# Latent attention on Trainium2: splitting queries and keys with tokens on partitions, and turning them by transposing DMAs

## The chip, the cores and the metric

One core of a Trainium2 chip runs the whole program. The metric is the device time of one execution in microseconds.

## The reference

Two layers work on 512 tokens of width 1024, all in float32. The first is multi-head latent attention with 16 heads, the second a sparse attention that the change doesn't touch. Cut to what matters of the first:

```python
def mla_mixer(h, pos, w_in, g_cq, w_uq, g_ckv, w_ukv, g_q, g_k, w_out):
    ...
    q = (rms_norm(c_q, g_cq) @ w_uq).reshape(B, S, MLA_HEADS, MLA_QK)
    kv = (rms_norm(c_kv, g_ckv) @ w_ukv).reshape(B, S, MLA_HEADS, MLA_NOPE + MLA_V)
    k_nope, v = kv[..., :MLA_NOPE], kv[..., MLA_NOPE:]
    k_pe = jnp.broadcast_to(k_pe[:, :, None, :], (B, S, MLA_HEADS, MLA_ROPE))
    k = jnp.concatenate([k_pe, k_nope], axis=-1)
    q = rope(rms_norm(q, g_q), pos, MLA_ROPE)
    k = rope(rms_norm(k, g_k), pos, MLA_ROPE)
    o = causal_block_attention(q, k, v, MLA_QK ** -0.5)
    o = o.reshape(B, S, MLA_HEADS * MLA_V) * jax.nn.silu(z)
    return o @ w_out
```

A query or key has 192 elements: 64 that are rotated (rope) and 128 plain ones (nope). A value has 128.

## The kernel before, in words

Five engines run programs of their own, each in order, and meet only by semaphores. Products of float32 are made as three products of a high and a low half (`mm3`, L95).

The stage of the change makes the scores and the values of the latent layer, head by head. Its unit is a slot `s`: head `s // 4`, query tile `i = s % 4` of 128 tokens, which sees `i + 1` key tiles. Each engine has a function `step(s)` that lists its work of a slot, and `slots` (L1086) calls it for s from -8 (`KV0`) to 65, so the order on each engine is written out by hand and work for later slots is mixed in:

- PE (L1285): the scores of slot s (five matmuls, L1236), `turn` of key tile s + 4 (four fp32 transposes, L1217), the kv projection of tile s + 8 (L1198), in slots with i = 1 the values of the head before (L1273), the transposes of the probabilities of slot s - 1 (L1252), and in even slots from -2 to 52 the q projection (L1179) of a tile of two heads. The q projection uses bank 4 alone and waits until DVE has scaled the tile before (`q_scaled`); the kv projection soon uses bank 5 alone and waits until ACT has copied the tile before (`kv_out`).
- ACT (L1688): squares of q (`q_stats`, L1632, in odd slots), the high half of the turned tile (`high`, L1656), squares and copy of kv (`kv_stats`, L1642), in slots with i = 2 the high half of kv weights and in every second slot with i = 0 of q weights (L1624, L1616), probabilities and z from PSUM (L1671, L1676), the exponential (L1663).
- DVE (L2343): the row maximum (L2307), the scaled plain key (`scale_k`, L2287), in slots with i = 3 probabilities, the scaled query (`scale_q`, L2262), the low halves of the turned tile (`low`, L2295, three subtractions), the gate, the sum's reciprocal, low halves of weights.
- POOL (L2013): in slots with i = 0 or 1 a scaling of z (L2006), in odd slots the key factors and the scaled rotary key (`k_factors_of`, L1969), then the rotation of the query tile made in the slot before (`rotate`, L1983), in even slots the factor of the new query tile (`q_factor`, L1962), which waits for the squares that ACT makes in the slot after.
- SP (L1057): loads of weights, each when its buffer is free.

`turn` takes a float32 query row of 256 elements (`qn`: rotary part twice, then plain) and a key row of the same form (`kn`), and transposes each in two pieces of 128 columns into a PSUM bank. `high` and `low` then make float16 halves of them in `qkT_hi` and `qkT_lo`, which `scores` reads. A turned tile is used by the scores four slots later.

Of the kernel before, what the change touches and what calls it, by code (L numbers as in the profile page):

```python
# [24 lines left out]
P = 128  # L25
# [18 lines left out]
QRING = 6  # L44
WIDE = 2 * ROPE + NOPE
# [56 lines left out]
def trunk(nc, x, positions, inv_freq, norm_g, mla_w_in, mla_g_cq, mla_w_uq, mla_g_ckv, mla_w_ukv,  # L102
          mla_g_q, mla_g_k, mla_w_out, nsa_w_in, nsa_g_q, nsa_g_k, nsa_pe_k, nsa_w1_k, nsa_w2_k,
          nsa_pe_v, nsa_w1_v, nsa_w2_v, nsa_w_out, out):
    with ExitStack() as whole:
# [48 lines left out]
        LATENT_GAINS = 2 * GAIN_POWER + GAIN_SUM  # L154
        GAIN_STEPS = 2 * LATENT_GAINS
# [17 lines left out]
        with ExitStack() as layer:  # L173
            z_sb = at_slab("z_sb", 0, [P, NT, ZZ])
            with ExitStack() as ctx:
# [16 lines left out]
                qn = place("qn", 22 * KB, [P, QRING, 2, WIDE])  # L192
# [25 lines left out]
                qkT_hi = [place(f"qkT_hi{a}", (54 + 8 * a) * KB, [P, 4, SEQ], F16) for a in range(2)]  # L218
                qkT_lo = [place(f"qkT_lo{a}", (70 - 4 * a) * KB, [P, 3, SEQ], F16) for a in range(2)]
                kn = place("kn", 86 * KB, [P, QRING, WIDE])  # L220
                rot = place("rotq", 92 * KB, [P, 4, 2, HALF0])
                sq_junk = place("sq_junk", 93 * KB, [P, 2 * QK + NOPE])
                below = [place(f"below{a}", (58 + 2 * a) * KB, [P, SEQ]) for a in range(2)]
# [32 lines left out]
                x_bank = [bank[6], bank[7]]  # L256
# [4 lines left out]
                kv_done, k_squares, kv_out, k_factors, k_scaled, k_rotated = (sem(n) for n in (  # L261
                    "kv_done", "k_squares", "kv_out", "k_factors", "k_scaled", "k_rotated"))
                x_free = sem("x_free")
                x_done, x_hi = sem("x_done"), sem("x_hi")
# [4 lines left out]
                SLOTS0, KV0, T0 = H * NT, -8, -4  # L269
# [5 lines left out]
                x_tile = lambda s: s - T0 if 0 <= s - T0 < SLOTS0 else None  # L275
# [699 lines left out]
                def _(sp):  # L975
# [87 lines left out]
                    for g in range(1, NM):  # L1063
# [28 lines left out]
                def _(pe):  # L1092
# [124 lines left out]
                    def turn(m):  # L1217

                        n, t = m // NT, m % NT
                        mq = n // 2 * NT + t  # L1220
                        pe.wait_ge(q_rotated, mq + 1)
                        pe.wait_ge(k_rotated, m // 2 + 1)
                        pe.wait_ge(k_scaled, m + 1)
                        if m == 1:
                            pe.wait_ge(z_sum, Z_STEPS * NZ)
                        if m > 1:
                            pe.wait_ge(x_free, m - 1)
                        dst = x_bank[m % 2]
                        q, k = qn[:, mq % QRING, n % 2, :], kn[:, m % QRING, :]
                        for part, src in enumerate((q, k)):  # L1230
                            nc.tensor.transpose(dst[:, 2 * part * P:(2 * part + 1) * P], src[:, 2 * ROPE:WIDE], ident[:, :])  # L1231
                            last = nc.tensor.transpose(dst[:, (2 * part + 1) * P:(2 * part + 2) * P],  # L1232
                                                       src[:, 0:2 * ROPE], ident[:, :])
                        last.then_inc(x_done, 1)

                    def scores(s):  # L1236
                        a, i = s // NT % 2, s % NT
                        pe.wait_ge(x_free, s + 1)
                        if s == 0:
                            pe.wait_ge(q_scaled, NT)  # L1240
                        if s == 1:
                            pe.wait_ge(kv_out, 2 * NT)
                        if s > 1:
                            pe.wait_ge(max_done, s - 1)
                        tok, keys = slice(i * P, (i + 1) * P), slice(0, (i + 1) * P)
                        hi, lo = qkT_hi[a], qkT_lo[a]
                        dst = score_bank[i % 2][:, keys]
                        mm3(nc, dst, (hi[:, 0, tok], lo[:, 0, tok]), (hi[:, 2, keys], lo[:, 1, keys]), start=True, stop=False)
                        nc.tensor.matmul(dst, hi[:, 1, tok], hi[:, 3, keys], start=False, stop=False)
                        nc.tensor.matmul(dst, hi[:, 1, tok], lo[:, 2, keys], start=False, stop=True).then_inc(s_done, 1)  # L1250
# [258 lines left out]
                def _(act):  # L1509
# [132 lines left out]
                    def kv_stats(m):  # L1642
# [4 lines left out]
                        if m >= NT:  # L1647
                            act.wait_ge(k_scaled, m - NT + 1)
# [7 lines left out]
                    def high(m):  # L1656
                        act.wait_ge(x_done, m + 1)
                        t = m % NT
                        nc.scalar.activation(qkT_hi[m // NT % 2][:, :, t * P:(t + 1) * P],  # L1659
                                             x_bank[m % 2][:, :].rearrange("p (a t) -> p a t", a=4),  # L1660
                                             ACT.Copy).then_inc(x_hi, 1)
# [26 lines left out]
                    def step(s):  # L1688
                        if q_tile(s - 1):
                            q_stats(q_tile(s - 1))  # L1690
                        if x_tile(s) is not None:
                            high(x_tile(s))
# [14 lines left out]
                        if s == T0:  # L1707
                            z_leave(NB - 1)
                        if s == T0 + 1:
# [189 lines left out]
                def _(pool):  # L1899
# [58 lines left out]
                    pool.wait_ge(z_used, NB - 5)  # L1958
                    nc.gpsimd.memset(qkT_lo[0][ROPE:P, 2, :], 0.0)
                    o.link(nc.gpsimd.memset(qkT_lo[1][ROPE:P, 2, :], 0.0))  # L1960
# [8 lines left out]
                    def k_factors_of(m):  # L1969
# [8 lines left out]
                        nc.gpsimd.tensor_tensor(kn[:, m % QRING:m % QRING + 2, 0:2 * ROPE].rearrange("p m (c d) -> p m c d", c=2),  # L1978
# [4 lines left out]
                    def rotate(m):  # L1983
# [3 lines left out]
                        q = qn[:, m % QRING, :, :]  # L1987
                        halves = q[:, :, ROPE:2 * ROPE].rearrange("p h (c d) -> p h c d", c=2)
                        both = lambda d0: q[:, :, 0:2 * ROPE].rearrange("p h (c d) -> p h c d", c=2)[:, :, :, d0:d0 + HALF0]
                        twice = lambda r: rot[:, r].unsqueeze(2).to_broadcast([P, 2, 2, HALF0])  # L1990
# [5 lines left out]
                        nc.gpsimd.tensor_tensor(both(0), twice(0), twice(3), ALU.subtract)  # L1996
                        nc.gpsimd.tensor_tensor(both(HALF0), twice(1), twice(2), ALU.add).then_inc(q_rotated, 1)
# [15 lines left out]
                    def step(s):  # L2013
                        if s >= NT and s % NT < 2:
                            scale_z(s // NT - 1, s % NT)
                        if k_tile(s) is not None and s % 2:
# [51 lines left out]
                def _(dve):  # L2068
# [193 lines left out]
                    def scale_q(m):  # L2262

                        dve.wait_ge(q_factors, m + 1)
                        for c in range(2):
                            last = nc.vector.scalar_tensor_tensor(qn[:, m % QRING, c, ROPE:WIDE], q_of(m)[:, c * QK:(c + 1) * QK],
# [3 lines left out]
                    def rotate(m):  # L2270

                        dve.wait_ge(q_scaled, m + 1)
                        q = qn[:, m % QRING, :, :]
                        x1, x2 = q[:, :, ROPE:ROPE + HALF0], q[:, :, ROPE + HALF0:2 * ROPE]
                        both = lambda d0: q[:, :, 0:2 * ROPE].rearrange("p h (c d) -> p h c d", c=2)[:, :, :, d0:d0 + HALF0]
# [311 lines left out]
```

## Time and profile before

| | us |
|---|---|
| median of 3 runs | 868.58 (868.13 to 869.23) |
| the profiled execution | 868.95 |
| its span, first to last instruction | 867.2 |
| PE busy | 848.3 (98%) |
| DVE busy | 562.8 (65%) |
| ACT busy | 502.0 (58%) |
| POOL busy | 485.5 (56%) |

The granted TensorE clock is full in the whole span. PE, DVE, ACT and POOL are TensorE, VectorE, ScalarE and GpSimd; SP issues DMAs. Busy time counts the instructions' own durations; those of pipelined matmuls overlap, so the distance of their starts, and not their duration, says what one costs. An engine at 98% bounds the kernel, and idle time of the others costs nothing as long as nobody waits for them.

### The profile page before, as it was taken

Reading aid. Unit: us, or ns where it says so; the run is one execution under the profiler, and the core shown is the slowest. Engines: PE = TensorE matmul, PEld = TensorE weight load, DVE = VectorE, ACT = ScalarE, POOL = GpSimd, SP = SyncE. Lnnn points to the kernel's source line nnn. Section 1 sums busy time; section 2 is a strip of 40 time slices with the busy share of each in tenths; the row PEclk is TensorE's granted clock in tenths of the full one; section 3 lists DMA queues with packets and bytes.
Section 4 is the critical chain, followed back from the end, with each engine's and each line's share of the span. In section 5 each row is a group of like instructions: output and inputs, shape, how many; then the busy total and the mean of one; then the engine's idle time right before and its main releaser. Section 6 shows DMA issues by size and latency. Waiting matters only on the chain.

```text
span 867.2 us, 16773 instructions
## 1 busy us (share of the span) xinstructions
PE 848.3 (98%) x6041; PEld 709.4 (82%) x6041; DVE 562.8 (65%) x1607; ACT 502.0 (58%) x1151; POOL 485.5 (56%) x627
## 2 busy tenths in 40 slices
PE   6999999999999999999999999999999999999998
PEld 6999998888888888778888888778887677777786
DVE  5899988887878787653111113278689688888521
ACT  6456667887877778652134223434443789898610
POOL 2000407876767686343347424366675699999731
PEclk9999999999999999999999999999999999999999
DMA  6433322111111101122227222222233100100011
GB/s 217 131 98 98 98 79 77 39 52 51 43 28 37 53 14 50 49 97 97 96 93 134 93 92 65 80 97 74 79 97 97 50 3 2 51 3 2 2 49 49
DMA packets 39324, 58.93 MB, mean 68 GB/s; under 512 B 8757, under 2 KB 22346, under 8 KB 39242
## 3 DMA queue, kind: packets, MB, share of 16 engines
q1 hardware_dynamic: 39200, 57.85, 21.4%
q8 instruction: 49, 0.80, 0.4%
q14 instruction: 33, 0.27, 0.1%
q10 hardware_dynamic: 42, 0.01, 0.0%
HBM read 55.63 MB, written 2.10 MB: 67 GB/s over the span
## 4 chain that ended last, share of the span: by engine, by line
PE 85%; DVE 8%; ACT 3%; issue 2%; POOL 1%; DMA 0%; ACTq 0%; DVEq 0%; POOLq 0%
PE bank L97 19%; PE bank L99 18%; PE bank L98 18%; PE bank L1280 4%; DVE w_lo L2180 2%; PE bank L502 2%; PE bank L484 2%; PE bank L1263 2%; PE bank L511 2%; PE bank L503 2%; PE bank L1231 1%; PE bank L1232 1%; PE bank L591 1%; PE bank L592 1%; PE bank L590 1%
## 5 line engine op out<-in xcount | busy, mean ns | idle before, releaser
L2003 POOL TENSOR_TENSOR w_lo<-w_raw,w_hi 128x2048 fp32r<-128x2048 f32 (+1 forms) x26 | 118.4, 4554 | 124.0 <-ACT w_hi L1728 123.9
L97 PE MATMUL bank<-w_hi,h_hi 128*128 128x512 f32 (+3 forms) x472 | 171.4, 363 | 1.7 <-DVE h_lo L2100 1.0
L99 PE MATMUL bank<-w_hi,h_lo 128*128 128x512 f32 (+3 forms) x472 | 166.8, 353 | 0.0
L98 PE MATMUL bank<-w_lo,h_hi 128*128 128x512 f32 (+3 forms) x472 | 166.8, 353 | 0.0
L1728 ACT ACTIVATE w_hi<-w_raw 128x2048 fp32r<-128x2048 f32 (+1 forms) x26 | 49.2, 1893 | 94.0 <-PE bank L99 94.0
L97 PEld LDWEIGHTS bank<-w_hi,h_hi 128*128 128x128 f32 x472 | 88.7, 188 | 15.1 <-issue 3.4
L99 PEld LDWEIGHTS bank<-w_hi,h_lo 128*128 128x128 f32 x472 | 88.7, 188 | 11.5
L98 PEld LDWEIGHTS bank<-w_lo,h_hi 128*128 128x128 f32 x472 | 88.9, 188 | 10.1
L789 POOL TENSOR_TENSOR p<-kvr,p 128x512 f16<-128x512 f32 (+1 forms) x96 | 88.5, 942 | 10.1 <-ACT p L705 9.9
L97 PE MATMUL bank<-w_hi,o_hi 128*128 128x512 f32 x192 | 77.2, 402 | 0.8 <-DVE o_lo L2340 0.8
L99 PE MATMUL bank<-w_hi,o_lo 128*128 128x512 f32 x192 | 75.8, 395 | 0.0
L98 PE MATMUL bank<-w_lo,o_hi 128*128 128x512 f32 x192 | 75.8, 395 | 0.0
L97 PE MATMUL bank<-w_hi,c_hi 128*128 128x256 f32 (+1 forms) x224 | 75.6, 337 | 0.0
L98 PE MATMUL bank<-w_lo,c_hi 128*128 128x256 f32 (+1 forms) x224 | 68.3, 305 | 0.0
L99 PE MATMUL bank<-w_hi,c_lo 128*128 128x256 f32 (+1 forms) x224 | 68.3, 305 | 0.0
L702 ACT ACTIVATE kvr<-bank,g_cols 128x512 f32<-128x512 f32 (+1 forms) x96 | 60.6, 632 | 7.5 <-PE bank L518 7.5
L839 DVE CUSTOM_DVE_ANT_0 scored<-bank,band 128x128 f32<-128x128 f32 (+3 forms) x128 | 56.1, 483 | 10.3 <-PE bank L484 10.3
L705 ACT ACTIVATE p<-bank,g_cols 128x512 f16<-128x512 f32 (+1 forms) x96 | 60.8, 633 | 0.0
L2313 DVE CUSTOM_DVE_ANT_0 below<-bank,band,g_cols 128x128 f32<-128x128 f32 (+1 forms) x64 | 34.4, 538 | 23.3 <-PE bank L1250 23.0
L1659 ACT ACTIVATE qkT_hi<-bank 128x512 f16<-128x512 f32 x64 | 38.3, 598 | 12.6 <-PE bank L1232 12.5
L97 PEld LDWEIGHTS bank<-w_hi,o_hi 128*128 128x128 f32 x192 | 36.1, 188 | 9.1 <-POOL w_lo L2003 1.0
L97 PEld LDWEIGHTS bank<-w_hi,c_hi 128*128 128x128 f32 x224 | 42.2, 188 | 1.3
(367 smaller groups left out, 2440.9 us busy)
## 6 DMA issues: line engine op xcount, KB each, us to landing
w_raw<-in_nsa_w_in SPq DMA_DIRECT2D x10, 1024.0 KB, 5.0
w_raw<-in_mla_w_in SPq DMA_DIRECT2D x8, 1024.0 KB, 5.2
w_raw<-in_mla_w_out SPq DMA_DIRECT2D x8, 1024.0 KB, 5.0
w_raw<-in_nsa_w_in SPq DMA_DIRECT2D x8, 984.0 KB, 5.0
w_raw<-in_nsa_w_out SPq DMA_DIRECT2D x4, 1024.0 KB, 5.1
w_raw<-in_mla_w_uq SPq DMA_DIRECT2D x7, 576.0 KB, 4.2
w_raw<-in_mla_w_ukv SPq DMA_DIRECT2D x15, 256.0 KB, 2.7
w_raw<-in_mla_w_in SPq DMA_DIRECT2D x4, 704.0 KB, 5.7
```

Of the source, the lines that this page charges most:

```text
L97: nc.tensor.matmul(out, a[0], b[0], start=start, stop=False)
L98: nc.tensor.matmul(out, a[0], b[1], start=False, stop=False)
L99: return nc.tensor.matmul(out, a[1], b[0], start=False, stop=stop)
L702: nc.scalar.activation(p32(k, u), src, ACT.Exp, scale=score_scale[:, 0:1])
L705: nc.scalar.activation(piece_of(p1, n, u), src, ACT.Exp, scale=score_scale[:, 0:1]).then_inc(exp_done, 1)
L789: nc.gpsimd.tensor_tensor(piece_of(p2, n, u), p32(k, u), piece_of(p1, n, u), ALU.subtract).then_inc(sub_done, 1)
L839: last = nc.vector.tensor_tensor_reduce(scored[k % 2][:, w * keys:(w + 1) * keys], first_bank(k)[:, w * keys:(w + 1) * keys], band[:, SEQ ...
L1280: last = nc.tensor.matmul(o_bank[:, j * P:SEQ], kv_sb[:, h % 4 * NT + j, NOPE:WKV], probT[h % 2][:, j * ROW + j * P:j * ROW + SEQ], start= ...
L1659: nc.scalar.activation(qkT_hi[m // NT % 2][:, :, t * P:(t + 1) * P], x_bank[m % 2][:, :].rearrange("p (a t) -> p a t", a=4), ACT.Copy).the ...
L1728: nc.scalar.activation(w_hi[g % 2][:, :, 0:width], w_raw[g % 2][:, :, 0:width], ACT.Copy).then_inc(m_hi, 1)
L2003: nc.gpsimd.tensor_tensor(w_lo[g % 2][:, :, 0:width], w_raw[g % 2][:, :, 0:width], w_hi[g % 2][:, :, 0:width].bitcast(F32), ALU.subtract). ...
L2313: nc.vector.tensor_tensor_reduce(below[i % 2][:, 0:keys], score_bank[i % 2][:, 0:keys], band[:, SEQ - keys:SEQ], score_scale[:, 1:2], -LEA ...
```

## The change

Queries and keys are split into float16 halves while tokens are still on partitions, and the halves are transposed by DMAs straight into the layout that the scores read. The new rows are `q16` (384 columns: low rotary, high rotary, high plain, low plain) and `k16` (512: high plain, low plain, high rotary twice, low rotary with zeros ahead).

- PE loses `turn` in every slot. The scores wait for the DMAs of their tile.
- SP issues two transposing DMAs a tile, `turn(s + 4)`, once DVE has made the low halves, the head two before has been scored, and the turn before the last has landed. Loads of weights follow in the same queue behind the turn.
- ACT loses `high`. At the start of a slot's step it makes the high half of the plain key of tile s + 6 (`key_high`, waits for POOL's rotary key) and, in even slots, of the query tile projected two slots before (`query_high`, waits for POOL's or DVE's rotation).
- DVE loses `scale_k` and `low`, and makes `key_low` (two operations) and `query_low` (two, in even slots) after them.
- POOL writes the rotary key as float16 into `k16`, after the DMAs of its last use, and the rotated query once in place of twice, 64 columns a result.
- The norm's weight of the plain key part is multiplied into the query's, one operation on DVE in an earlier stage.
- The query ring shrinks from 6 to 3 tiles (`Q32`); `q16` holds 6, `k16` 3 pairs. POOL's two memsets become three, for the zeros of `k16`, and wait for later products. The load of `mid_piece(1)` stands inside SP's loop. A table load of ACT and one leave of z keep their slots.

SP:

```diff
+                    def turn(m):
+                        n, t = m // NT, m % NT
+                        mq, tok = n // 2 * NT + t, slice(t * P, (t + 1) * P)
+                        if m >= 2:
+                            all_landed(sp, m - 2)
+                        if n >= 2:
+                            sp.wait_ge(s_done, NT * (n - 1))
+                        sp.wait_ge(x_lo, q_pieces[mq])
+                        sp.dma_start_transpose(qkT[n % 2][:, 0:3, tok], q16[:, mq % Q16, n % 2, :]).then_inc(x_landed[m % 2], 16)
+                        sp.wait_ge(x_lo, k_pieces[m])
+                        sp.dma_start_transpose(qkT[n % 2][:, 3:7, tok], k16_of(m)).then_inc(x_landed[m % 2], 16)
...
                     for s in range(KV0, SLOTS0):
-                        if (k_weights(s) or 0) > 1:
-                            load_kv(k_weights(s))
-                        if (q_weights(s) or 0) > 1:
-                            load_q(q_weights(s))
+                        if s == SLOTS0 - 12:
+                            mid_piece(1)
+                        if 0 <= s + AHEAD < SLOTS0:
+                            turn(s + AHEAD)
+                        if (k_weights(s + 4) or 0) > 1:
+                            load_kv(k_weights(s + 4))
+                        if (q_weights(s + 4) or 0) > 1:
+                            load_q(q_weights(s + 4))
```

PE:

```diff
                     def scores(s):
-                        pe.wait_ge(x_free, s + 1)
+                        all_landed(pe, s)
...
                     def step(s):
                         if 0 <= s < SLOTS0:
                             scores(s)
-                        if x_tile(s) is not None:
-                            turn(x_tile(s))
```

ACT (`k_split(s)` is key tile s + 6, `q_split(s)` the query tile of slot s - 2):

```diff
-                    def high(m):
...
+                    def key_high(m):
+                        act.wait_ge(kv_out, m + 1)
+                        act.wait_ge(k_rotated, m // 2 + 1)
+                        nc.scalar.activation(k16_of(m)[:, 0:NOPE], kv_sb[:, m % (4 * NT), 0:NOPE], ACT.Copy,
+                                             scale=ms_k[:, m % NT:m % NT + 1]).then_inc(x_hi, 1)
+                    def query_high(m):
+                        act.wait_ge(q_rotated, m + 1)
+                        if m >= Q16:
+                            all_landed(act, (m - Q16) // NT * 2 * NT + NT + (m - Q16) % NT)
+                        nc.scalar.activation(q16[:, m % Q16, :, ROPE:ROPE + QK], qn[:, m % Q32, :, :], ACT.Copy).then_inc(x_hi, 1)
...
                     def step(s):
+                        if k_split(s) is not None:
+                            key_high(k_split(s))
+                        if q_split(s) is not None:
+                            query_high(q_split(s))
                         if q_tile(s - 1):
                             q_stats(q_tile(s - 1))
-                        if x_tile(s) is not None:
-                            high(x_tile(s))
                         if k_tile(s):
                             kv_stats(k_tile(s))
```

POOL:

```diff
                     def k_factors_of(m):
...
+                        if m >= 2 * KPAIRS:
+                            all_landed(pool, m - 2 * KPAIRS)
+                            all_landed(pool, m - 2 * KPAIRS + 1)
...
                     def rotate(m):
...
-                        nc.gpsimd.tensor_tensor(both(0), twice(0), twice(3), ALU.subtract)
-                        nc.gpsimd.tensor_tensor(both(HALF0), twice(1), twice(2), ALU.add).then_inc(q_rotated, 1)
+                        nc.gpsimd.tensor_tensor(q[:, :, 0:HALF0], rot[:, 0], rot[:, 3], ALU.subtract)
+                        nc.gpsimd.tensor_tensor(q[:, :, HALF0:ROPE], rot[:, 1], rot[:, 2], ALU.add).then_inc(q_rotated, 1)
```

DVE:

```diff
-                    def scale_k(m):
...
-                    def low(m):
...
+                    def key_low(m):
+                        dve.wait_ge(x_hi, k_pieces[m])
+                        k, factor = k16_of(m), ms_k[:, m % NT:m % NT + 1]
+                        nc.vector.scalar_tensor_tensor(k[:, NOPE:2 * NOPE], kv_sb[:, m % (4 * NT), 0:NOPE], factor,
+                                                       k[:, 0:NOPE], ALU.mult, ALU.subtract)
+                        nc.vector.scalar_tensor_tensor(k[:, KCOLS - ROPE:KCOLS], kpe_sb[:, m % NT, :], factor,
+                                                       k[:, 2 * P:2 * P + ROPE], ALU.mult, ALU.subtract).then_inc(x_lo, 1)
+                    def query_low(m):
+                        dve.wait_ge(x_hi, q_pieces[m])
+                        q, whole_q = q16[:, m % Q16, :, :], qn[:, m % Q32, :, :]
+                        nc.vector.tensor_tensor(q[:, :, 2 * P:3 * P], whole_q[:, :, ROPE:QK], q[:, :, P:2 * P], ALU.subtract)
+                        nc.vector.tensor_tensor(q[:, :, 0:ROPE], whole_q[:, :, 0:ROPE], q[:, :, ROPE:P],
+                                                ALU.subtract).then_inc(x_lo, 1)
```

## Rows read from the trace of the kernel before

**Rows 1.** The page, the chain that ended last, by engine.

```profile
PE 85%; DVE 8%; ACT 3%; issue 2%; POOL 1%; DMA 0%; ACTq 0%; DVEq 0%; POOLq 0%
```

**Rows 2.** Stretch table, us 200 to 250: length, busy by engine, clock, DMA share, GB/s.

```profile
200.00:250.00 50.00, 50.00 (x355) 42.75 (x354) 38.97 (x123) 39.91 (x136) 35.19 (x76) 1.00 0.15 46
```

**Rows 3.** The chain in order of time, values of two heads: start, us, what.

```profile
236.94 2.16 PE bank L1280 x8
...
251.25 2.16 PE bank L1280 x8
```

**Rows 4.** PE, one line over the run, then its timeline: start, us, line, operation.

```profile
L1231 PE MATMUL bank<-ident,qn x64: 270/273/303, 139.9 to 352.5; 128*128 128x128 f32 x64
...
244.33 0.27 PE L1231 MATMUL bank<-ident,qn 128*128 128x128 f32 x1
244.44 0.27 PE L1232 MATMUL bank<-ident,qn 128*128 128x128 f32 x1
...
247.35 0.60 PE L1263 MATMUL bank<-ident,prob 128*128 128x128 f32 x4
```

**Rows 5.** Timeline of ACT over one head.

```profile
242.04 0.63 ACT L1630 ACTIVATE w_hi<-w_raw 128x512 fp32r<-128x512 f32 x1
...
243.69 0.34 ACT L1638 ACTIVATE sq_junk<-bank 128x192 f32<-128x192 f32 x1
...
246.92 0.20 ACT L1667 ACTIVATION_READ_ACCUMULATOR prob<-below,negmax 128x1 f32 x1
247.01 0.59 ACT L1659 ACTIVATE qkT_hi<-bank 128x512 f16<-128x512 f32 x1
247.55 0.28 ACT L1649 ACTIVATE sq_junk<-bank 128x128 f32<-128x128 f32 x1
...
248.18 1.16 ACT L1622 ACTIVATE w_hi<-w_raw 128x1152 fp32r<-128x1152 f32 x1
249.24 0.60 ACT L1674 ACTIVATE probT<-bank 128x512 f32<-128x512 f32 x1
...
250.10 0.33 ACT L1638 ACTIVATE sq_junk<-bank 128x192 f32<-128x192 f32 x1
...
250.62 0.22 ACT L1638 ACTIVATION_READ_ACCUMULATOR sq_junk<-bank 128x1 f32 x1
```

**Rows 6.** Timeline of POOL over the same head.

```profile
246.13 0.20 POOL L1974 TENSOR_TENSOR ms_k<-ms_k,ms_c 128x2 f32<-128x2 f32 x1 [0.57 <-ACT sq_junk L1649]
...
247.46 0.61 POOL L1978 TENSOR_TENSOR kn<-kpe_sb,ms_k 128x256 f32<-128x256 f32 x1
248.03 0.46 POOL L1994 TENSOR_TENSOR rotq<-qn,tcos 128x128 f32<-128x128 f32 x1
...
248.99 0.48 POOL L1996 TENSOR_TENSOR qn<-rotq 128x128 f32<-128x128 f32 x1
249.44 0.50 POOL L1997 TENSOR_TENSOR qn<-rotq 128x128 f32<-128x128 f32 x1
...
250.91 1.03 POOL L1966 TENSOR_TENSOR ms_q<-ms_q,kpe_ms 128x2 f32<-128x2 f32 x1 [0.28 <-ACT sq_junk L1638]
...
252.70 0.61 POOL L2011 TENSOR_TENSOR z_sb<-z_sb,rinv 128x256 f32<-128x256 f32 x1
```

**Rows 7.** Groups by line, us 180 to 500: busy us, mean ns, idle before.

```profile
L2291 DVE SCALAR_TENSOR_TENSOR kn<-kv_sb,ms_k,gk 128x128 f32<-128x128 f32 x48 | 22.0, 458 | 0.0
L2300 DVE TENSOR_TENSOR qkT_lo<-bank,qkT_hi 128x256 f16<-128x256 f32 x51 | 21.2, 415 | 1.4 <-ACT qkT_hi L1659 1.4
...
L1967 POOL TENSOR_TENSOR ms_q<-ms_q,minus_half 128x2 f32<-128x2 f32 x23 | 16.8, 731 | 1.8
...
L1966 POOL TENSOR_TENSOR ms_q<-ms_q,kpe_ms 128x2 f32<-128x2 f32 x22 | 8.5, 386 | 27.6 <-ACT sq_junk L1638 27.6
```

**Rows 8.** The DMA view, issues by tile: KB each, median us to landing.

```profile
w1k<-in_nsa_w_k SPq DMA_DIRECT2D x1, 1152.0 KB, 8.7
...
gq<-in_mla_g_q SPq DMA_DIRECT2D x1, 96.0 KB, 2.7
```

More of the change, by code:

```diff
@@ L43 @@
 WQ, WKV = 2 * QK, NOPE + DV0
-QRING = 6
-WIDE = 2 * ROPE + NOPE
+Q32, Q16, KPAIRS = 3, 6, 3
+QCOLS, KCOLS = 3 * P, 4 * P
 G, HPG, DK, DV = 4, 4, 96, 64
@@ L191, in trunk @@
                 h_lo = place("h_lo", 38 * KB, [P, DM // P, SEQ], F32R)
-                qn = place("qn", 22 * KB, [P, QRING, 2, WIDE])
+                k16 = [place(f"k16_{b}", (22, 24, 31)[b] * KB, [P, 2, KCOLS], F16) for b in range(KPAIRS)]
+                qn = place("qn", 26 * KB, [P, Q32, 2, QK])
                 kv_sb = place("kv_sb", 38 * KB, [P, 4 * NT, WKV])
@@ L216, in trunk @@
                 wh_first = place("wh_first", 54 * KB, [P, KQ * WQ + KKV * WKV])
-                qkT_hi = [place(f"qkT_hi{a}", (54 + 8 * a) * KB, [P, 4, SEQ], F16) for a in range(2)]
-                qkT_lo = [place(f"qkT_lo{a}", (70 - 4 * a) * KB, [P, 3, SEQ], F16) for a in range(2)]
-                kn = place("kn", 86 * KB, [P, QRING, WIDE])
+                qkT = [place(f"qkT{a}", (54 + 7 * a) * KB, [P, 7, SEQ], F16) for a in range(2)]
+                q16 = place("q16", 83 * KB, [P, Q16, 2, QCOLS], F16)
                 rot = place("rotq", 92 * KB, [P, 4, 2, HALF0])
                 sq_junk = place("sq_junk", 93 * KB, [P, 2 * QK + NOPE])
-                below = [place(f"below{a}", (58 + 2 * a) * KB, [P, SEQ]) for a in range(2)]
+                below = [place(f"below{a}", (68 + 2 * a) * KB, [P, SEQ]) for a in range(2)]
                 prob = place("prob", 34 * KB, [P, 2, SEQ])
@@ L274, in trunk @@
                 k_tile = lambda s: s - KV0 if 0 <= s - KV0 < SLOTS0 else None
-                x_tile = lambda s: s - T0 if 0 <= s - T0 < SLOTS0 else None
+                k_split, q_split = (lambda s: k_tile(s - 2)), (lambda s: q_tile(s - 2))
+                k_pieces, q_pieces, pieces = {}, {}, 0
+                for s in range(KV0, SLOTS0):
+                    for tile, count in ((k_split(s), k_pieces), (q_split(s), q_pieces)):
+                        if tile is not None:
+                            pieces += 1
+                            count[tile] = pieces
+                k16_of = lambda m: k16[m // 2 % KPAIRS][:, m % 2, :]
+                all_landed = lambda eng, m: eng.wait_ge(x_landed[m % 2], 32 * (m // 2 + 1))
                 q_weights = lambda s: (s + 12) // 8 if (s + 12) % 8 == 0 and (s + 12) // 8 < H // 2 else None
@@ L1986, in rotate @@
                         pool.wait_ge(q_scaled, m + 1)
[L1987 to L1990, printed above, removed]
+                        q = qn[:, m % Q32, :, :]
+                        halves = q[:, :, 0:ROPE].rearrange("p h (c d) -> p h c d", c=2)
                         cos = tcos[:, t, 0:HALF0].unsqueeze(1).unsqueeze(1).to_broadcast([P, 2, 2, HALF0])
```

105 lines of the change are left out of this document (34 added, 71 removed).

## The prediction

> **What bounds the kernel now.** I read four views, from the whole to one head. First the chain that ended last: 85% of the span lies on PE, and ACT, POOL and DMA together on about 4% [rows 1], so what PE no longer does is a gain unless something new holds it. Then the stretch table of the stage that the change touches, scores and values of the latent layer: from 200 to 250 us PE is busy all 50 us, ACT 39.9, DVE 39.0, POOL 35.2 [rows 2]. There is no idle time on PE to win, and the other three have 10 to 15 us in 50. Third, the pieces of the chain give the period: the value products of two consecutive heads start at 236.94 and 251.25 [rows 3], so a head (four slots) takes 14.31 us, all of it PE work. Last, the timelines of one head, because what counts is in which order the in-order queues of ACT and POOL reach things [rows 5, 6].
>
> **The gain on PE.** Four fp32 transposes of 128x128 leave each slot. Their displayed 273 ns overlap; two in sequence start 0.11 us apart (244.33, 244.44) [rows 4]. So a slot loses 4 x 0.11 = 0.44 us, a head 1.76 us, and the 64 slots (x64 in the row, from 139.9 to 352.5 us) 28.2 us. The score products keep their five matmuls. If PE stayed the bound a head would take 14.31 - 1.76 = 12.55 us.
>
> **Work that moves but is not on the path.** On DVE, kn (458 ns) and the low halves (415 ns for the widest of three) go, 0.87 us a slot or more [rows 7]. The key's low half is one 128-wide operation like kn and one 64-wide, at most 0.92 us, the query's two, at most 0.83 us every second slot. DVE thus gains at most 4 x 0.92 + 2 x 0.83 - 4 x 0.87 = 1.9 us a head, on some 39.0/50 x 14.31 = 11.1 us [rows 2]: it stays below 13.1 us, and I cost it at nothing. If the cover were gone (a head of 12.55 us) it would cost up to 0.5 us a head. The extra gain product on DVE runs once: 0 to 0.5 us like kn, 0.3 taken. The two memsets of POOL now wait for one or more later z blocks; POOL had nothing before its first factor, so 0. SP issues 128 more DMAs and reaches the loads of the weights after the turn of the same slot, about four slots before their split; four slots are 14.3 us [rows 3] and the longest load of the run takes 8.7 [rows 8], so 0 as long as the turns do not stall the queue.
>
> **The new wait.** ACT now begins the step of a slot with the key's high half, which waits for the product that POOL makes last in its key factors, and in even slots with the query's high half, which waits for POOL's rotation. That rotation is the last thing POOL does in the slot before, and it hangs on ACT itself: squares of q (ACT), factor (POOL), key factors (POOL), rotation (POOL), high half (ACT), and behind it on ACT's queue the squares and the copy of the next kv tile, the splits, the probabilities and the exponential. PE waits for that copy (bank 5 is single), for the exponential and for the probabilities. In the kernel before, the same rotation was needed only by a transpose two or more slots later. The trace shows how late it is: ACT began the step of the slot with one key tile at 247.01 [rows 5], POOL ended the rotation at 249.44 + 0.50 = 249.94 [rows 6]. ACT would have stood 2.9 us there.
>
> So the period is no longer a sum of PE work but a loop from ACT to POOL and back, closed once in two slots. All terms are starts of successive rows [rows 5, 6] or means [rows 7]:
> - squares of q to the end of the second read: 250.62 + 0.22 - 250.10 = 0.74
> - to POOL: 250.91 - 250.84 = 0.07
> - factor of q: means 0.386 + 0.731 + 0.07 between them = 1.19. Bounds: without a disturbance 0.20 + 0.07 + 0.70 = 0.97 (the 0.20 is the 2-column product at 246.13), disturbed 252.70 - 250.91 = 1.79. The mean is taken, as the new DVE work reads SBUF more
> - key factors with the 256-wide product: 248.03 - 246.13 = 1.90
> - rotation: two products 248.99 - 248.03 = 0.96, then two results that are 64 wide in place of 128. A 128-wide one takes 0.47 at pitch 0.45, a 2-wide one 0.20; I take 0.32 each: 1.60. Bounds 1.36 and 1.91 (as now)
> - to ACT: 0.07, as to POOL
> - query high half, 384 columns: no row. 192 columns take 0.33, 512 take 0.59; between them 0.50, and 0.12 of it overlaps the next, 0.38. Bounds 0.2 and 0.54 (247.01 to 247.55)
> - squares and copy of kv: 248.18 - 247.55 = 0.63
> - key high half of the next slot, 128 columns: like the first of the kv squares, 0.28 less 0.10 overlap, 0.18
>
> That is 6.76 for each of the two turns. The turn through the slot with one key tile adds the probabilities and exponential, 250.10 - 249.24 = 0.86, and in every other head the split of the q weights, 249.24 - 248.18 = 1.06, half of it 0.53: 8.15. The turn through the slot with three adds the split of kv, probabilities, z and exponential, 243.69 - 242.04 = 1.65, and POOL's scaling of z (252.70, 0.61, pitch 0.6 [rows 6]): 9.01. Together 17.16 us a head against 12.55 of PE work: the loop is the bound, and PE waits 4.6 us a head. Against today's 14.31 that is +2.85.
>
> Query tiles from the fifth on are made in even slots from -2 to 52: 27 gaps, 13.5 heads. 13.5 x 2.85 = +38.5. In the slots 53 to 59 no query tile is in the way and 7 x 0.44 = 3.1 us are won, less about 0.25 us where the exponential is now late: 246.92 + 0.20 + 0.04 against transposes that would start at 247.35 - 0.44 = 246.91 [rows 4, 5]. I take -2.5. The slots before -2 are bounded from -3 (some turns leave PE) to +5 (first transposing DMAs); I take 0. Sum: 38.5 - 2.5 + 0.3 = +36.3 on the profiled execution's 868.95 us, which is 905.3; it stands 0.4 above the median of 868.58. Predicted: 905.
>
> **The transposing DMAs.** No row shows one. Near ones by size: 96 KB landed in 2.7 us; the longest row of all, 1152 KB, in 8.7 [rows 8]. A turn is issued about four slots before its scores, 16 us at the new pace, and two turns may be in flight, so at 2.7 us they are hidden: nothing is taken. With 8.7 us each, one after the other, they are the rival below. The Trainium skill, Advanced Engine Details and Errata, section X-Bar Transpose (TRN2), has transposing DMAs as fast as regular ones; by that they stay hidden here. No run so far shows it.
>
> **Rivals.**
> 1. *The wait is covered and PE stays the bound*: faster. It needs POOL to end the rotation before ACT gets there. For it speaks that ACT, DVE and POOL have room in every stretch; against it the 2.9 us at 247.01 and that both turns of the loop, 17.16 us, would have to shrink below 12.55. It decides at 14.31: below that the change gains. Price: -28.2 + 15 heads x 0.25 = -24.4, with the 0.3: 845.
> 2. *The transposing DMAs bound it*: much slower. The key buffers are three pairs; POOL's key product waits in the last slot of a head for the first two turns of the same head, which may leave only after the scores three slots earlier. With 8.7 us for each of the pair, one after the other, this is 17.4 us, and with POOL's and ACT's part (about 3) 20.4 a head: +6.1 x 13.5 = +82, 951. It decides where a turn takes over about 6 us to land, half of the three slots (some 12 us) that the two turns have. By the Trainium skill, VectorE: DVE Perf Modes, section The three transpose paths, a crossbar transpose of 128x128 takes 1309 ns; were that its rate, the seven of a slot would take 9.2 us, a head 36.8, and the kernel 16 x 22.5 = 360 us longer, about 1229.
> 3. *Both sides cancel*: the loop comes out at 14.3. The loop would have to lose 2.85 a head, three times what the lower bounds of its two POOL terms give together.
>
> **How the numbers follow.** The loop gets 0.79, rival 1 0.12, rival 2 0.07, rival 3 0.02. Own range of the loop: low ends (factor 0.97, rotation 1.36) give 2 x 0.46 = 0.9 less a head, -12.4; with -3 at the start and a shorter query half -5: 885, and 878 with some slack in the turns. High ends (rotation 1.91, factor 1.79) give 2 x 0.91 = 1.8 more, +24.6, with +5 at the start: 935. The range 878 to 935 leaves out rivals 1 and 2 and ends there, as about 2 in 10 are outside. Faster by over 0.2% 0.12, within 0.2% (what a measurement of this kernel can tell from no change) 0.02, slower 0.86.
>
> **What would show it.** Right: a head of some 17 us between value products, PE idle some 4 to 5 us of it, before kv products and transposes of probabilities, released by ACT; ACT idle before the query's high half, released by POOL's rotation; POOL waiting for ACT's squares. Nobody waits for DVE's low halves or for SP. Wrong: a head near 12.6 with PE full (rival 1), or POOL and ACT waiting for DMAs on q16 and k16 (rival 2). A rotation much shorter than 1.4 us, or squares of q that ACT reaches before its exponential, would break the loop.

## The result, and the profile after

The changed kernel takes 916.69 us (median of 4 runs, 916.29 to 918.26) where the kernel before, run beside it, takes 868.73: a ratio of 1.0554, 95% interval 1.0541 to 1.0567. The profiled execution's span is 914.7 us against 867.2, so 47.5 us are to be found. The prediction had 905, slower, and a range of 878 to 935.

The stretch table of the changed kernel, same columns as [rows 2]; the two short stretches lie at the start of the stage.

```profile
142.00:150.00 8.00, 4.38 (x19) 4.17 (x20) 4.62 (x17) 3.78 (x15) 4.56 (x12) 0.64 0.28 57
150.00:158.00 8.00, 4.92 (x25) 4.35 (x24) 3.25 (x11) 5.07 (x18) 4.55 (x11) 0.71 0.19 52
200.00:250.00 50.00, 39.96 (x248) 31.02 (x248) 29.97 (x93) 33.25 (x122) 26.75 (x63) 1.00 0.40 84
```

TensorE had no idle time from 200 to 250 us and now has 10 us of it (3.4 us a head, where the prediction's sign was 4 to 5), while VectorE, ScalarE and GpSimd are all less busy than before: nothing is saturated. Who waits for whom stands in the table of waits, 170 to 400 us of the changed kernel (engine, what, line, releaser: us in total, times, longest us).

```profile
POOL ms_q L1980 <- ACT sq_junk L1642: 87.1, 26, 3.9
ACT k L1664 <- POOL k L1995: 37.1, 27, 1.8
PE bank L97 <- ACT kv_sb L1657: 31.7, 33, 1.5
DVE k L2307 <- ACT k L1664: 31.6, 36, 1.9
...
ACT q L1672 <- POOL qn L2012: 27.4, 26, 1.1
DVE qn L2284 <- POOL ms_q L1981: 21.4, 26, 1.1
```

GpSimd waits for ScalarE's squares of the query, ScalarE for GpSimd's last key product and last rotation, TensorE for the copy that ScalarE makes behind them. Each query tile goes once round, 26 of them in this stretch. One turn of this loop, on ScalarE and on GpSimd (timelines: start, us, engine, line, operation, in brackets the idle time before it and who ended it):

```profile
254.16 0.34 ACT L1642 ACTIVATE sq_junk<-bank 128x192 f32<-128x192 f32 x1
...
254.67 0.23 ACT L1642 ACTIVATION_READ_ACCUMULATOR sq_junk<-bank 128x1 f32 x1
...
258.04 0.40 ACT L1664 ACTIVATE k<-kv_sb,ms_k 128x128 f16<-128x128 f32 x1 [1.81 <-POOL k L1995]
259.48 0.52 ACT L1672 ACTIVATE q<-qn 128x384 f16<-128x384 f32 x1 [1.04 <-POOL qn L2012]
259.91 0.26 ACT L1653 ACTIVATE sq_junk<-bank 128x128 f32<-128x128 f32 x1
...
260.52 0.60 ACT L1685 ACTIVATE probT<-bank 128x512 f32<-128x512 f32 x1
...
261.38 0.40 ACT L1664 ACTIVATE k<-kv_sb,ms_k 128x128 f16<-128x128 f32 x1
261.68 0.33 ACT L1642 ACTIVATE sq_junk<-bank 128x192 f32<-128x192 f32 x1
```

```profile
255.04 0.20 POOL L1980 TENSOR_TENSOR ms_q<-ms_q,kpe_ms 128x2 f32<-128x2 f32 x1 [3.89 <-ACT sq_junk L1642]
...
255.99 0.20 POOL L1988 TENSOR_TENSOR ms_k<-ms_k,ms_c 128x2 f32<-128x2 f32 x1
...
257.32 0.62 POOL L1995 TENSOR_TENSOR k<-kpe_sb,ms_k 128x256 f16<-128x256 f32 x1
257.90 0.46 POOL L2009 TENSOR_TENSOR rotq<-qn,tcos 128x128 f32<-128x128 f32 x1
...
259.13 0.32 POOL L2012 TENSOR_TENSOR qn<-rotq 128x64 f32<-128x64 f32 x1
```

From squares to squares it is 261.68 - 254.16 = 7.52 us, and but for the hand-overs (0.14 and 0.03 us) one of the two always works: while ScalarE stands, GpSimd works, and the other way round.

**Where the 47.5 us came from.** I take the starts of the value products of each head. Before, head 0's are at 165.26, head 12's at 336.91, head 15's at 370.43 us; after, at 177.28, 379.14 and 417.99.

| part | before | after | difference |
|---|---|---|---|
| to the values of head 0 | 165.26 | 177.28 | +12.0 |
| twelve heads | 171.65 | 201.86 | +30.2 |
| last three heads | 33.52 | 38.85 | +5.3 |
| all behind it | | | -0.1 |

In the middle a head alternates between 16.7 and 17.05 us; it took 14.30. Two starts of value products in TensorE's timeline, after, for those of [rows 3]:

```profile
244.78 2.42 PE L1286 MATMUL bank<-probT,kv_sb 128*128 128x512 f32 x8 [0.56 <-ACT probT L1685]
...
261.50 2.32 PE L1286 MATMUL bank<-probT,kv_sb 128*128 128x512 f32 x8
```

### The profile page after: what moved, and what is told of

The parts are those of the page before. It is cut to its first block, busy times and chain, and to the rows that moved or that the text cites. A ratio compares the mean times of both kernels' runs of the same rounds, so it can differ in the third digit from the quotient of the medians.

```text
span 914.7 us, 16352 instructions
## 1 busy us (share of the span) xinstructions
PE 841.8 (92%) x5785; PEld 688.9 (75%) x5785; DVE 544.1 (59%) x1544; ACT 497.2 (54%) x1183; POOL 468.1 (51%) x628
## 2 busy tenths in 40 slices
DMA packets 100763, 73.60 MB, mean 80 GB/s; under 512 B 70197, under 2 KB 83786, under 8 KB 100682
## 4 chain that ended last, share of the span: by engine, by line
PE 54%; ACT 2%; issue 1%; POOL 1%; DVE 0%; DMA 0%; ACTq 0%; POOLq 0%; SPq 0%
PE bank L97 12%; PE bank L99 12%; PE bank L98 12%; PE bank L510 2%; PE bank L492 2%; PE bank L519 2%; PE bank L511 2%; PE bank L599 1%; PE bank L600 1%; PE bank L598 1%; PE bank L577 1%; PE bank L1403 1%; PE bank L526 1%; PE bank L478 1%; PE bank L1419 1%
## 5 line engine op out<-in xcount | busy, mean ns | idle before, releaser
L97 PE MATMUL bank<-w_hi,c_hi 128*128 128x256 f32 (+1 forms) x224 | 79.2, 354 | 40.2 <-ACT kv_sb L1657 37.1
L1980 POOL TENSOR_TENSOR ms_q<-ms_q,kpe_ms 128x2 f32<-128x2 f32 x32 | 7.9, 247 | 101.5 <-ACT sq_junk L1642 101.5
L2307 DVE SCALAR_TENSOR_TENSOR k<-kv_sb,ms_k,k 128x128 f16<-128x128 f32 x64 | 29.4, 459 | 38.0 <-ACT k L1664 37.2
L1664 ACT ACTIVATE k<-kv_sb,ms_k 128x128 f16<-128x128 f32 x64 | 25.9, 404 | 46.3 <-POOL k L1995 46.3
```

Source lines behind the costliest of these rows:

```text
L97: nc.tensor.matmul(out, a[0], b[0], start=start, stop=False)
L1664: nc.scalar.activation(k16_of(m)[:, 0:NOPE], kv_sb[:, m % (4 * NT), 0:NOPE], ACT.Copy, scale=ms_k[:, m % NT:m % NT + 1]).then_inc(x_hi, 1)
L2307: nc.vector.scalar_tensor_tensor(k[:, NOPE:2 * NOPE], kv_sb[:, m % (4 * NT), 0:NOPE], factor, k[:, 0:NOPE], ALU.mult, ALU.subtract)
```

## The experiments

The theory: the high halves stand at the head of ScalarE's step, ahead of squares, copy and exponential, and wait there for GpSimd, which waits for those squares; queue order makes the loop, and the amount of work or the DMAs do not. The rivals: GpSimd simply has too much work in a row, or the turned tiles come late. Ratios are to the kernel before, with 95% intervals.

**1. Both halves late.** ScalarE makes its high halves behind the slot's exponential, VectorE its low halves behind everything else of the slot. Not one instruction is added or dropped.

```diff
 # ScalarE, step(s)
-    key_high(k_split(s)); query_high(q_split(s))      # first in the step
     ...
     exponential(s)
+    key_high(k_split(s)); query_high(q_split(s))
 # VectorE, step(s)
-    key_low(k_split(s)) ... query_low(q_split(s))
     ...
     split_kv(k_weights(s))
+    key_low(k_split(s)); query_low(q_split(s))
```

> The changed kernel with ACT's two high halves moved to the end of its step, behind the exponential, and DVE's low halves to the end of its step. Loop theory (ACT waits for POOL's rotation and everything queued behind it is late): the loop opens, PE is nearly the bound again, a head takes 12.6 to 13.3 us in place of the changed kernel's 16.9, and the kernel takes 848 to 862 us, less than the kernel before. Rival (the transposing DMAs, or the lost room in buffers, hold the stage): the order inside a step changes nothing, a head stays at 16.9 and the kernel at 917 within 3 us.

Measured: 863.56 us (862.77 to 863.78), ratio 0.9939 (0.9924 to 0.9954): 0.6% faster than the kernel before, 53 us faster than the change, and 1.6 us above the range that was expected. A head takes 13.60 and 12.98 us in turn. Its stretch table, and one timeline row each of ScalarE and GpSimd where the loop was:

```profile
200.00:250.00 50.00, 47.80 (x317) 39.52 (x316) 39.00 (x118) 41.13 (x152) 38.88 (x82) 1.00 0.54 115
```

```profile
254.66 0.53 ACT L1672 ACTIVATE q<-qn 128x384 f16<-128x384 f32 x1 [0.60 <-POOL qn L2012]
```

```profile
255.95 0.20 POOL L1980 TENSOR_TENSOR ms_q<-ms_q,kpe_ms 128x2 f32<-128x2 f32 x1 [1.32 <-ACT sq_junk L1642]
```

TensorE is back at 96%, and GpSimd waits 1.32 us where it waited 3.89; its wait for the squares adds up to 23.7 us in 24 waits (170 to 340 us) in place of 87.1 in 26 (170 to 400). The loop was made by the order. It also isolates the gain that the change was to bring: TensorE's own work is 47.80/50 x 13.30 = 12.71 us a head, against 14.30.

**2. One more product in the loop.** GpSimd makes the rotation's first product once more, into scratch, ahead of each rotation.

```diff
+    o.link(nc.gpsimd.tensor_tensor(extra, halves, cos, ALU.mult))
     nc.gpsimd.tensor_tensor(products(0), halves, cos, ALU.mult)
```

> The changed kernel with one more product on POOL ahead of each rotation of a query tile, into a scratch tile that nobody reads, with a wait for its end: about 0.42 to 0.55 us each. Loop theory: it lies on the loop twice in a head, so a head grows by 0.85 to 1.1 us and the kernel by 12 to 15 us (28 tiles x 0.5 = 14), to about 930. Rival (PE, ACT or the DMAs bound the stage): POOL is busy 27 us in 50 and has room, so the kernel stays within 2 us of 917.

Measured: 933.96 us, ratio 1.0752 (1.0734 to 1.0769), 17.3 us above the change. That is 2.3 us more than the 15 expected at most; 2.8 of the 17.3 come before the values of head 0 (180.03 against 177.28). The product starts 0.54 us ahead of the next (256.86 to 257.40), and a head grows by 1.16 us, two products and a little: GpSimd's time counts in full, though GpSimd is busy only half of the time.

**3. The query's halves alone late.** Only `query_high` and `query_low` move.

> The changed kernel with only the query's halves moved to the end of the steps of ACT and DVE; the key's high half stays first on ACT. Loop theory: the rotation (1.5 us) and the query's high half (0.4) leave the loop, and the loop through the key factors stays: 16.9 - 2 x 1.6 is 13.7, with PE's own waits 13.7 to 14.6 a head, kernel 866 to 882. Rival (only the wait for the key's factors matters): stays within 5 us of 917. Rival (only the rotation matters): as e1, 848 to 862.

Measured: 882.2 us, ratio 1.0155 (1.0135 to 1.0175), 0.2 us above what was expected; a head takes 14.42 and 14.82 us. Most of the loss goes with the query half. What stays is the key half's wait for GpSimd's key product, 41.0 us of ScalarE in 26 waits from 170 to 390 us.

**4. The turns one slot later** (`AHEAD` 3 in place of 4).

> The changed kernel with every turn issued one slot later (three slots ahead of its scores in place of four). Loop theory: the transposing DMAs have slots to spare (2.6 us to land), nothing changes: 917 within 3 us. Rival (the DMAs hold the stage): one slot less of cover shows as waits of PE for qkT, over 5 us more.

Measured: 917.01 us, ratio 1.0556, heads of 16.72 and 17.05 us as in the change. The transposing DMAs are hidden in it; a landing takes 2.6 us (the DMA view: tiles, count, us to landing).

```profile
qkT<-q SPq DMA_TRANSPOSE x64, 2.6
qkT<-k SPq DMA_TRANSPOSE x64, 2.5
```

**5. ScalarE's high halves alone late.** VectorE's low halves keep their place ahead of the gains.

> The changed kernel with only ScalarE's high halves moved behind the slot's exponential; VectorE's low halves stay ahead of the query's gains and of the other work of their slot. Theory (the loop over GpSimd and both in-order engines): ScalarE's squares no longer stand behind a rotation, but VectorE now waits for the later high halves ahead of its gains, so the loop is only partly opened: 15.5 to 16.2 us a head, 895 to 905 in all. Rival, that ScalarE's place in the line alone is the cause: as when both are moved, 13.3 us a head and about 864. Rival, that VectorE's place alone is the cause: no gain, 917.

Measured: 912.46 us (911.81 to 913.12), ratio 1.0503 (1.0484 to 1.0523): none of the three numbers. The waits from 170 to 400 us show the loop that took the first one's place:

```profile
DVE k L2307 <- ACT k L1664: 93.7, 53, 4.3
POOL rotq L2009 <- DVE qn L2284: 39.7, 25, 2.5
POOL ms_q L1980 <- ACT sq_junk L1642: 34.1, 25, 1.8
```

VectorE's low half waits in every slot for a high half that ScalarE makes behind its exponential, and behind that low half VectorE's next row maximum and gains are queued, for which the next exponential and the rotation wait. So it closes through VectorE once a slot, and costs 17.2 us a head. A step moved on one engine needs its consumer moved on the other.

**6. The stage's end: GpSimd's subtraction later.** In the change one low half on VectorE took 4.41 us in place of 0.35, beside GpSimd's 4.5 us subtraction of the weights for the layer behind (timelines of VectorE and of GpSimd):

```profile
390.62 0.35 DVE L2307 SCALAR_TENSOR_TENSOR k<-kv_sb,ms_k,k 128x128 f16<-128x128 f32 x1 [0.94 <-ACT k L1664]
...
393.58 4.41 DVE L2307 SCALAR_TENSOR_TENSOR k<-kv_sb,ms_k,k 128x128 f16<-128x128 f32 x1 [1.94 <-ACT k L1664]
397.92 0.27 DVE L2309 SCALAR_TENSOR_TENSOR k<-kpe_sb,ms_k,k 128x64 f16<-128x64 f32 x1
```

```profile
393.33 4.51 POOL L2018 TENSOR_TENSOR w_lo<-w_raw,w_hi 128x2048 fp32r<-128x2048 f32 x1 [1.39 <-ACT w_hi L1741]
```

```diff
     if s == SLOTS0 - 7:
+        pool.wait_ge(x_lo, pieces)      # the last low half
         mid_low(0)
```

> The changed kernel with one more wait: GpSimd starts its subtraction of the weights of the layer behind the stage (128x2048, 4.5 us) only when VectorE's last low half is made. My theory of the 5.3 us that the stage's end loses: VectorE's low half at 393.58 took 4.41 us because that subtraction ran beside it (0.35 us elsewhere), and the last maximum and exponential stood behind it. Then the last low half is back at some 0.35 us and the time falls by 3 to 4 us, to 913 to 914. Rival: the subtraction only fills time that the last heads lose anyway behind GpSimd's rotations, or it now starts late and holds up the layer behind the stage: no change, 916 to 918.

Measured: 914.83 us (914.74 to 915.32), ratio 1.0532 (1.0517 to 1.0546). That low half is back at 0.35 us, and the last three heads take 36.10 us in place of 38.85, 2.75 less. The subtraction, now from 395.15 to 399.67, met the next such instruction, which took 1.77 us where the same one took 0.69 in experiment 3 (at 367.04). That the kernel gained only 1.9 us has another reason: the profiled execution was 1.3 us late already at 105.73 us, where that of the change stands at 104.42, before the added wait can act. Why is not shown.

```profile
398.45 1.77 DVE L2353 TENSOR_TENSOR o_lo<-z_sb,o_hi 128x512 fp32r<-128x512 f32 x1 [2.08 <-ACT o_hi L1751]
400.14 0.73 DVE L2327 CUSTOM_DVE_ANT_0 below<-bank,band,g_cols 128x512 f32<-128x512 f32 x1
```

**7. The same wait in the version of experiment 1.**

> The version with all high and low halves late, and GpSimd's weight subtraction behind the last low half as well. There a low half took 1.62 us at 343.36 with ScalarE 3.87 us late ahead of it, beside GpSimd's 4.52 us subtraction. Theory: 1 to 2.5 us less than with the halves late alone (863.56), 861 to 862.5. Rival: nothing, since the stage's end is by then bound by the last row maxima and exponentials: 863 to 864.

Measured: 865.21 us (863.97 to 867.15), ratio 0.9963 (0.9949 to 0.9976): a miss, no faster than 863.56. The hold moved again, to an output half of 3.31 us (from 344.95; GpSimd's subtraction 343.20 + 4.51), and the last three heads take 38.9 us where experiment 1 has 38.3.

**8. The high halves behind the start's work too.** ScalarE's two evacuations of the phase ahead and its table load go ahead of the high halves; otherwise as 7.

> As the one before, and in each slot ScalarE's high halves stand also behind the work that it does only at the stage's start (two evacuations of the phase ahead and the loading of the exponential's table). Theory: the start, where TensorE stood 4.25 us and its granted clock then fell, loses part of that: 1 to 3 us less, 859 to 861. Rival: the start waits for VectorE (that 4.25 us gap ended with VectorE's low half of the weights), which this leaves alone: no change.

Measured: 863.18 us (862.27 to 865.0), ratio 0.9938 (0.9926 to 0.9951), 2.0 below 7 and short of the 859 to 861 expected; the times of the two overlap. In the traces only 0.9 us of that is the start (values of head 0 at 166.19 for 167.05), and 0.4 of the 0.9 was there at 104 us, ahead of the stage (104.41 for 104.83), so a small gain at best.

**9. The subtraction in four**, 128x512 each, and no added wait; otherwise as 8.

```diff
-    nc.gpsimd.tensor_tensor(w_lo[:, :, :], w_raw[:, :, :], w_hi[:, :, :], ALU.subtract)
+    for k in range(4):
+        nc.gpsimd.tensor_tensor(w_lo[:, k, :], w_raw[:, k, :], w_hi[:, k, :], ALU.subtract)
```

> The last version (all halves late, also at the start), but GpSimd no longer waits for the last low half: its subtraction for the layer behind the stage is four instructions of 128x512 in place of one of 128x2048. In three versions a VectorE instruction that reads two SBUF operands and meets the 4.5 us subtraction ended just behind it (393.58 + 4.41 us against 393.33 + 4.51; 398.45 + 1.77 against 395.15 + 4.52; 344.95 + 3.31 against 343.20 + 4.51), so it is held until that instruction ends. Theory: beside quarters of some 1.1 us it is held 1.1 us at most. The last low half and the first low half of the attention's output then take under 1.6 us, and the stage's end loses 2 to 3 us less: 860 to 861.5 against 863.18. Rival: the two engines share the port evenly, by time; then quarters change nothing, 863.

Measured: 862.54 us (860.06 to 864.4), ratio 0.9928 (0.9914 to 0.9942). The three last heads take 38.1 us where 8 had 39.0 and experiment 1, with the whole subtraction, 38.3; the times of 8 and 9 overlap, and the 860 to 861.5 expected were not reached: inconclusive here.

**10. The subtraction in four in the changed kernel**, nothing else.

> The changed kernel with GpSimd's first weight subtraction in four instructions of 128x512, nothing else. Theory as for the one before: of the 5.3 us more that the stage's end took, the low half of 4.41 us was 4.06, and it goes down to 1.5 us at most; putting the subtraction later (914.83) had only moved the hold to the output's low half (1.77 us at 398.45). So 913 to 914.5 against 916.69. Rival: the end is bound by ScalarE's and VectorE's order there, 916 to 917.

Measured: 913.57 us (913.19 to 914.04), ratio 1.0515 (1.0502 to 1.0529), as expected; the last three heads take 35.7 us in place of 38.85, which is the whole 3.1 us. The four of GpSimd, in one row, and VectorE beside them:

```profile
393.13 5.00 POOL L2020 TENSOR_TENSOR w_lo<-w_raw,w_hi 128x512 fp32r<-128x512 f32 x4 [1.39 <-ACT w_hi L1741]
```

```profile
393.38 1.17 DVE L2313 SCALAR_TENSOR_TENSOR k<-kv_sb,ms_k,k 128x128 f16<-128x128 f32 x1 [1.95 <-ACT k L1664]
394.47 1.29 DVE L2315 SCALAR_TENSOR_TENSOR k<-kpe_sb,ms_k,k 128x64 f16<-128x64 f32 x1
```

With quarters of 5.00/4 = 1.25 us, each of the two is held to about the end of one quarter and no longer.

**11. The turns two slots later in the version of experiment 1** (`AHEAD` 2).

> The version with all halves late, with each tile's transposing DMAs issued two slots later on SyncE (two slots ahead of its scores in place of four), and the weights' loads where they were. In that version the halves of a tile are made in the slot four ahead of its scores, a slot is 3.3 us, and a turn is 2.5 us of SyncE and 2.6 us to land. Theory (the turns have slack, the prediction's second rival wrong by its cover as well as its price): two slots less are still 6.6 us against 2.6 us, and only a short slot of 2.1 us may show: 863 to 866. Rival: SyncE's 2.5 us a turn is near the shortest slots and collects behind a load, so the scores wait for a landing each head: 0.3 us a head or more, 868 to 875, with waits of TensorE for the turned tiles in the profile.

Measured: 867.8 us (866.67 to 868.84), ratio 0.9988 (0.9979 to 0.9997), 4.2 above 863.56 and between the two expectations. TensorE hardly waits for a turned tile (0.4 us in all, 0.8 in experiment 1); the landing is paid for elsewhere. From 170 to 340 us the waits have

```profile
POOL k L1995 <- DMA qkT<-k: 5.8, 7, 1.8
```

which 863.56's profile has not: the key buffers are three pairs, and a pair whose turn leaves later is free later. SyncE, too, stands at weight loads for VectorE's split (23.8 us in 11 waits, 7.8 in 6 before), with turns queued behind. With two slots less the cover is used up, though not where either theory looked.

## Why the prediction was right, and by how much it was off

**The bound.** Right: the period became a loop from ScalarE to GpSimd and back, closed once in two slots. Experiments 1 and 3 open it by order alone, experiment 2 lengthens it by what is put in. The condition of the first rival, GpSimd done before ScalarE arrives, was not met: every query half waited, 1.05 us each behind a wait of 0.8 to 1.8 us at the key half, 1.9 to 2.9 us together. The prediction had named one such wait, of 2.9 us.

**The loop's terms.** From the turn shown above, with the prediction's numbers behind each: squares 0.74 (0.74); to GpSimd 0.14 (0.07); query factor 255.99 - 255.04 = 0.95 (1.19); key factors and product 257.90 - 255.99 = 1.91 (1.90); rotation 259.45 - 257.90 = 1.55 (1.60); to ScalarE 0.03 (0.07); query half 0.43 (0.38); squares and copy 0.61 (0.63); probabilities and exponential 0.86 (0.86); key half 0.30 (0.18). Sum 7.52, where the prediction has 6.76 + 0.86 = 7.62. The turn before it, with the split of kv and the scaling of z, takes 254.16 - 245.28 = 8.88 (9.01), and a turn with the q weights' split 8.57, 1.05 more (1.06). Two heads are 33.8 us, 16.9 each, for a predicted 17.16. The one term that was chosen wrongly is the query factor: I took the mean, which disturbed instances had raised, and expected more disturbance, but the 2-wide operation's mean fell from 386 ns [rows 7] to 211. The lower bound, 0.97, was the value. In return both high halves cost 0.05 to 0.12 more.

**VectorE at nothing.** Right and generous: its work fell from 11.1 us a head to 39.00/50 x 13.30 = 10.4 in experiment 1, while the prediction allowed +1.9.

**TensorE's 1.76 us a head.** Measured as 14.30 - 12.71 = 1.59 in experiment 1.

**SP and the transposing DMAs at nothing.** Right for this kernel (experiment 4; landing 2.6 us against 2.7 taken from [rows 8]). The second rival fell by its price: 2.6 us a turn, and the pair overlaps. The Trainium skill, VectorE: DVE Perf Modes, section The three transpose paths, gives 1309 ns for a crossbar transpose of 128x128; the seven of a slot landed within 2.6 us of their two issues in the median, the second issue 1.2 us behind the first, not in 9.2, so the measurement decides against that figure as a rate. What experiment 11 adds, for the faster version of experiment 1, is that the cover was not endless: without two slots of it that version is 4.2 us slower.

**Start and end: the terms that failed.** The prediction of +36.3 on the profiled execution is 11.2 short of 47.5, and it is three errors, not one. They partly cancel, which is luck: the loop was put 4.5 us too high, the start and the end together 16.0 too low.

| term | predicted | measured |
|---|---|---|
| loop, 13.5 heads | +38.5 | 13.5 x 2.52 = +34.0 |
| start, beyond that | 0 (-3 to +5) | 12.0 - 1.5 x 2.52 = +8.2 |
| end | -2.5 | +5.3 |
| gain product | +0.3 | within the start |

The 1.5 heads are those of the 13.5 that lie ahead of the values of head 0. The start's +8.2 lies outside the -3 to +5 that the prediction gave it. At the *start* the same order acts in a pipeline that is not filled: TensorE stood, and its granted clock fell with it to 0.64 and 0.71 (the lower level, 1.2 GHz, in part of the stretch) where it was 1.00 before. The longest gap of TensorE there, in its timeline:

```profile
146.47 0.58 PE L97 MATMUL bank<-w_hi,c_hi 128*128 128x256 f32 x1 [3.62 <-ACT kv_sb L1657]
```

Experiment 1 has only +2.1 of the 12.0 left, so the order is the cause there as well. The share of the clock was not separated, but in experiment 1 it fell too, behind a gap of 4.25 us, to 0.59 (the same columns as above):

```profile
150.00:158.00 8.00, 7.13 (x31) 5.79 (x31) 4.18 (x15) 4.24 (x17) 4.98 (x14) 0.59 0.63 140
```

At the *end* the step "7 x 0.44 us are won" failed. I looked at what leaves TensorE there and not at what else is scheduled into those slots. Of the 7.8 us between -2.5 and +5.3, experiment 10 shows 3.1 to be the hold of VectorE by GpSimd's long subtraction, with what it brought about: 2.2 us of TensorE's wait for the exponential behind it (2.85 idle before 399.58, 0.61 in experiment 10), and 1.2 us of clock. Behind that wait the granted clock is 0.50 from 401 to 403 us, where it is 1.00 in experiment 10, and the six output products take 2.70 us (from 400.92) in place of 1.47. Against that stands 0.4 us by which the next wait is shorter.

The kernel before had the same subtraction (349.35, 4.54 us), but its last operation on the key copy ended at 349.23, just ahead, and its low halves read PSUM; only its first output half met the subtraction's end (353.45, 0.99 us, where the next took 0.66).

The rest is open in part. Experiment 10 still takes 2.2 us more in the last three heads than the kernel before, 1.7 of it between the values of heads 12 and 13 (11.99 for 10.26), where ScalarE still waits for one rotation (1.04 us before 384.93). The other 2.5 are the gain that did not come. Experiment 1 loses 4.7 us there with the loop gone. In it TensorE waits for a late exponential (336.19, 2.10 us idle; 346.51, 1.69), and behind each wait the granted clock falls to the lower level (0.50 from 338 to 340 and from 348 to 350 us), where the kernel before has 1.00 throughout. The eight value products of one head, before and in experiment 1:

```profile
347.17 2.32 PE L1280 MATMUL bank<-probT,kv_sb 128*128 128x512 f32 x8
```

```profile
337.54 4.09 PE L1286 MATMUL bank<-probT,kv_sb 128*128 128x512 f32 x8
```

From their start to that of the next instruction it is 3.93 us in place of 2.16, and the six output products behind the second wait take 2.70 us (from 347.85) in place of 1.47 (from 354.59): 3.0 of the 4.7 us are matmuls at the lower clock. Why the exponentials come late there no run took apart.

## What to carry to other kernels

When a step moves to an earlier place in a queue, write down what stands ahead of and behind it in that in-order queue, and follow every wait until it comes back to its own engine: a loop closed in n slots costs the sum of its pieces, however idle the engines are. The cure cost no instruction here (move the half behind the exponential, and its consumer too), and turned +5.5% into -0.6%.

Sum ends and starts of a stage on their own, from what is scheduled there, since the steady part came out within 4.5 us and the start and the end were each off by 8. A gap of TensorE can cost more than its length: at the end of experiment 1, gaps of 2.10 and 1.69 us were each followed by a lower granted clock, and the same matmuls took 3.0 us more.

## What the runs showed of the hardware

**VectorE is held by a GpSimd instruction.** Four times a VectorE instruction with two operands in SBUF began during GpSimd's 4.5 us subtraction and ended with it or up to 0.6 us behind (397.99 against 397.84; 400.22 against 399.67; 344.98 against 344.83; 348.26 against 347.71), in the change and in experiments 6, 1 and 7. The other seven traces with the whole subtraction, the kernel before among them, have one such instruction each at this place as well. Row maxima, which read PSUM and SBUF, went through at their usual length in it (0.62 us at 395.67 in experiment 6), and so did the low halves of the kernel before, which read PSUM and SBUF (0.43 us at 349.79). Cut into quarters it holds for 1.2 to 1.3 us. The Trainium skill, SBUF — State Buffer, section SBUF: two separate sides, says that these two engines take turns on a shared port, the first one for its whole instruction, when VectorE has two SBUF inputs and GpSimd reads SBUF. The traces agree.

**A transposing DMA is dear to issue.** SyncE's timeline of the changed kernel shows 1.2 us for each, and 0.37 to 0.58 for a load:

```profile
256.67 1.19 SPq L1074 DMA_TRANSPOSE qkT<-q  x1
257.90 1.27 SPq L1076 DMA_TRANSPOSE qkT<-k  x1
259.22 0.58 SPq L1009 DMA_DIRECT2D w_raw<-in_mla_w_uq  x1
```

The pair fills 2.5 of the 3.3 us of a slot in experiment 1, so that queue has little room for more in that version. It also makes 61,440 more packets below 512 bytes (70,197 in all).
